# A projection stage in which the new tokens' matrix products run in four column groups beside the first prompt tile's

## The chip, the cores and the metric

The kernel runs on one core of one Trainium2 chip. The core has five engines that run their own instruction lists and wait for each other through semaphores: TensorE (PE, matrix products into PSUM), VectorE (DVE), ScalarE (ACT), GpSimd (POOL) and SyncE (SP, which here only issues transfers). The metric is the time of one execution on the device in microseconds. The kernels of a comparison run on the same chip, and the median of the runs counts.

## The reference, cut to what matters

One layer of a decoder computes two things side by side: 1024 prompt tokens and 8 new tokens with 4096 cached positions each. Only its first stage matters here, the projection, and one piece of the attention of the new tokens that is computed meanwhile:

```python
q = p[..., :OFF_KV].reshape(B, T, NSA_HEADS, HEAD_DIM)          # p = rms_norm(x, g_attn) @ w_in
q = rope(rms_norm(q, g_q), pos)
k = rope(rms_norm(kv[:, :, :, 0], g_k[:, None, :]), pos)
v = kv[:, :, :, 1]
...
z = jnp.einsum('bthd,bshd->bhts', q, k)                         # new tokens against the cached keys of sb
```

`w_in` has 1024 rows and 2840 columns. The products `z` of the new tokens with their cached keys need one chunk of the projection (the sb queries) and 256 pages of 128 keys, which a table names.

## The kernel before, in words

`project` handles nine row tiles: tile 0 is the 8 new tokens, tiles 1 to 8 are 128 prompt rows each. PE turns a tile's `x` (`x_transposes`), multiplies it by six column chunks of `w_in` (`COLS`: five of 512 columns and one of 280), each chunk in eight steps of 128 rows, into one of four PSUM banks (`pp`). ACT saves each chunk with the row's scale into `proj_sb`. When all six are saved, ACT squares the 14 heads, and DVE rotates them (`rotate`): sum of squares, root (on ACT), two scalings, gain, two products with the rotation tables, and the last sum, which writes `roped`. PE then turns the heads in four groups (`head_transposes`, groups 0 and 1, later 2 and 3, since `pt` has two banks), ACT rounds them (`turned_hi`), DVE writes what the rounding left (`turned_lo`), and both are stored. The groups of a tile are handled inside the next tile's products.

Beside it runs the attention piece. SP loads key pages into six buffers (`key_pages`), POOL multiplies each by its query row into four buffers (`key_products`), and DVE sums each product (`reduce`). These sums stand at fixed places of DVE's list, counted by the table `PAGES`: so many pages ahead of each step, and in the column of the rotation the eight that are reduced between its steps (`own`). POOL can run four pages ahead of DVE, no more, and SP six ahead of POOL.

The order on each engine is written out by hand, and so is the order of SP's transfers: the new tokens' rows, the six chunks of `w_in` with the first prompt tile behind the third, the page table, gains and rotation tables, and then key pages with a prompt tile's rows (`load`) between them. The page loads wait until ACT has stored the scaled query rows (`sbq_stored`). A tile's `x` is squared by ACT (`square`) at the head of the tile before, ahead of that tile's first save. At the end of the stage all engines meet, and the next stage starts its own transfers.

Of the kernel before, what the change touches and what calls it, by code (L numbers as in the profile page):

```python
# [22 lines left out]
ALU = mybir.AluOpType  # L23
# [6 lines left out]
NB = 8  # L30
# [74 lines left out]
def project(nc, io, g):  # L105
# [3 lines left out]
    with ExitStack() as ctx:  # L109
# [31 lines left out]
        qb = sb("sb_q_rows", [P, 2, 512])  # L141
        sbq = qb[0:NB, 1, :]
# [13 lines left out]
        multiplied, reduced, rounded = map(sem, ("keys_multiplied", "keys_reduced", "turned_rounded"))  # L156
# [8 lines left out]
        PAGES = [(0, 0, 0, 8)] + [(8, 7, 8, 8)] * TILES  # L165
        FIRST = [[sum(map(sum, PAGES[:n])) + sum(PAGES[n][:k]) for k in range(5)] for n in range(NTILE)]
        pages = lambda n, k: range(FIRST[n][k], FIRST[n][k + 1])

        with nc.Block() as block:
            @block.sync  # L170
            def _(eng):
# [18 lines left out]

                load(0)
                eng.dma_start(gat[:, :], io["g_attn"].rearrange("a (k p) -> p (a k)", p=P), allow_slow_non_contiguous=True).then_inc(gat_loaded, 16)
                wv = io["w_in"][0].rearrange("(k p) n -> p k n", p=P)
                for c, (a, b) in enumerate(COLS):
                    eng.dma_start(w[:, :, a:b], wv[:, :, a:b]).then_inc(w_loaded[c], 16)
                    if c == 2:
                        load(1)
                eng.dma_start(table[:, :], io["page_table"].rearrange("b (o n) -> o (b n)", o=1)).then_inc(table_loaded, 16)
                for h in range(8):
                    eng.dma_start(gqk[:, h, :], io["g_q"][0].partition_broadcast(P)).then_inc(c_loaded, 16)  # L200
                for r in range(3):
                    for j in range(2):
                        eng.dma_start(gqk[:, 8 + 2 * r + j, :], io["g_k"][0, r].partition_broadcast(P)).then_inc(c_loaded, 16)
                eng.dma_start(rot[:, 0], io["c_rot"][TILES].rearrange("p (a e) -> p a e", a=2)).then_inc(c_loaded, 16)
                eng.dma_start(rot[:, 1:NTILE], io["c_rot"][0:TILES].rearrange("n p (a e) -> p n a e", a=2)).then_inc(c_loaded, 16)
                eng.wait_ge(table_loaded, 16)
                eng.wait_ge(sbq_stored, 16)
                for n in range(NTILE):
                    for m in pages(n, 0):
                        key_page(m)  # L210
                    if n + 2 < NTILE:
                        load(n + 2)
                    for k in (1, 2, 3):
                        for m in pages(n, k):
                            key_page(m)
# [9 lines left out]
            def _(eng):  # L225
# [9 lines left out]

                for m in range(NPG):
                    multiply(m)

            @block.scalar
            def _(eng):  # L240
# [12 lines left out]
                def store_rows(n):  # L253
# [14 lines left out]
                    eng.wait_ge(proj_saved, 6 * n + 6)  # L268
# [21 lines left out]
                square(0)  # L290
                for n in range(NTILE):
                    R, u = rows(n), n % 2
                    if n + 1 < NTILE:
                        square(n + 1)
                    for c, (a, b) in enumerate(COLS):
                        if n >= 2 and c == 0:
                            eng.wait_ge(sb_stored, 16 * (n - 1))
                            eng.wait_ge(turned, 4 * (n - 1))
                            eng.wait_ge(roped, n - 1)
                        if c == 0:  # L300
                            eng.wait_ge(x_rstd, n + 1)
                        eng.wait_ge(proj_done, 6 * n + c + 1)
                        eng.activation(pj[0:R, u, a:b], pp[0:R, (6 * n + c) % 4, 0:b - a], ACT.Copy, scale=ss[0:R, u, 1:2]).then_inc(proj_saved, 1)
                        if n == 0 and c == 0:
                            eng.drain()
                            eng.activation(sbq, pj[0:R, u, SBQ0:SBK0], ACT.Copy, scale=SCALE).then_inc(sbq_scaled, 1)
                            eng.wait_ge(sbq_scaled, 1)
                            eng.dma_start(io["sbq_s"], sbq).then_inc(sbq_stored, 16)
# [2064 lines left out]
```

## Time and profile before

| what | value |
|---|---|
| median of 3 runs | 2557.69 us (2557.21 to 2561.19) |
| the profiled execution's own time | 2565.99 us |
| its span, first to last instruction | 2564.4 us |
| granted TensorE clock, mean | 0.926 of full speed |
| busy: PE, DVE, ACT, POOL | 2274.3, 1213.3, 798.7, 712.9 us |
| first transfer of the next stage | 446.09 us |

Durations below come from the one profiled execution. All positions in time are microseconds from the start of its span. A timeline's row gives the start, the length, the engine and line, the operation with what it writes and reads, how many instructions were merged, and in brackets how long the engine had been idle and what it waited for.

### The profile page before, as it was taken

The page shows a single profiled execution, that of the slowest core. Times are in us where ns is not written, and L with a number is a line of the kernel's source. Part 1 is how long each engine was busy: PE and PEld are TensorE (multiplying, and loading weights), DVE is VectorE, ACT ScalarE, POOL GpSimd, SP SyncE. Part 2 cuts the span into 40 slices and gives each one's busy share as a digit, 9 for nine tenths or more (in the row PEclk, how much of TensorE's full clock was granted, in tenths as well). Part 3 has the DMA queues.
Part 4 walks back from the last instruction along what each step waited for, and adds up shares of the span by engine and source line. Part 5 has one row for each costly group of instructions (what it writes and reads, how often), then busy time and mean ns, then how long its engine had stood idle before and what let it go on. Part 6 is the DMA issues. An engine that isn't in the chain of part 4 may idle for free. (4 is left out here: it accounts for less than half of the span.)

```text
span 2564.4 us, 44988 instructions
## 1 busy us (share of the span) xinstructions
PE 2274.3 (89%) x13982; PEld 1856.0 (72%) x13982; DVE 1213.3 (47%) x1851; ACT 798.7 (31%) x1362; POOL 712.9 (28%) x780
## 2 busy tenths in 40 slices
PE   8999994798886768899899889697999999999998
PEld 2444442698883457677766677486999999999998
DVE  1778775233333246566566666663111111145554
ACT  2122221233330035545455555322111111133332
POOL 1998985565523512122122211000000000000000
PEclk9999997599998879878789999898999999999999
DMA  7688886644448463555265523322111111122200
GB/s 261 204 263 266 253 260 207 148 123 115 113 99 245 89 168 105 145 139 138 80 165 145 136 92 99 110 81 91 46 49 45 45 49 45 46 74 75 73 32 26
DMA packets 322185, 317.03 MB, mean 124 GB/s; under 512 B 132354, under 2 KB 230060, under 8 KB 321668
## 3 DMA queue, kind: packets, MB, share of 16 engines
q1 hardware_dynamic: 255124, 240.17, 31.6%
q0 software_dynamic: 18448, 46.72, 7.5%
q10 hardware_dynamic: 48432, 27.93, 3.9%
q8 instruction: 88, 1.44, 0.2%
q14 instruction: 93, 0.76, 0.1%
HBM read 283.00 MB, written 36.44 MB: 125 GB/s over the span
## 5 line engine op out<-in xcount | busy, mean ns | idle before, releaser
L234 POOL TENSOR_TENSOR key_products<-key_pages,sb_q_rows 128x512 f32<-128x512 f32 x256 | 341.0, 1373 | 83.4 <-DMA key_pages<-in_cache_sb_kv 54.9
L382 PE MATMUL pp<-w_in_sb,xT_sb 128*128 128x512 f32 (+3 forms) x864 | 357.8, 575 | 6.3 <-DMA w_in_sb<-in_w_in 6.3
L2084 PE MATMUL pg<-h_turned_hi,w_gu_hi 128*128 128x344 f32 x1056 | 338.2, 320 | 9.9 <-DVE h_turned_lo L2132 9.9
L2086 PE MATMUL pg<-h_turned_hi,w_gu_lo 128*128 128x344 f32 x1056 | 338.1, 320 | 0.0
L2085 PE MATMUL pg<-h_turned_lo,w_gu_hi 128*128 128x344 f32 x1056 | 337.9, 320 | 0.0
L382 PEld LDWEIGHTS pp<-w_in_sb,xT_sb 128*128 128x128 f32 (+1 forms) x864 | 157.5, 184 | 197.4 <-issue 190.2
L2195 POOL DMA_DIRECT2D out_y_prompt<-y_rows x32 | 17.5, 546 | 905.3 <-DVE y_rows L2253 905.3
L1012 POOL TENSOR_SCALAR late<-late 128x128 f32<-128x128 f32 (+3 forms) x64 | 105.3, 1645 | 525.5 <-DVE late L1259 525.4
L2127 DVE TENSOR_TENSOR w_gu_lo<-late,w_gu_hi 128x512 fp32r<-128x512 f32 x88 | 60.9, 692 | 401.9 <-ACT w_gu_hi L2097 401.9
L2213 PE MATMUL py<-w_down_hi,act_hi 128*128 128x256 f32 x704 | 202.6, 288 | 16.6 <-DVE w_down_lo L2270 16.6
L2084 PEld LDWEIGHTS pg<-h_turned_hi,w_gu_hi 128*128 128x128 f32 x1056 | 199.4, 189 | 10.3 <-issue 9.7
L2215 PE MATMUL py<-w_down_hi,act_lo 128*128 128x256 f32 x704 | 202.0, 287 | 0.0
L2214 PE MATMUL py<-w_down_lo,act_hi 128*128 128x256 f32 x704 | 202.0, 287 | 0.0
L2086 PEld LDWEIGHTS pg<-h_turned_hi,w_gu_lo 128*128 128x128 f32 x1056 | 199.4, 189 | 0.0
L543 POOL DMA_DIRECT2D late<-in_cache_nsa_kv x256 | 156.8, 617 | 152.3 <-issue 152.0
L2085 PEld LDWEIGHTS pg<-h_turned_lo,w_gu_hi 128*128 128x128 f32 x1056 | 199.1, 189 | 0.0
L391 DVE TENSOR_REDUCE z_all<-key_products 128x8 f32<-128x512 f32 x256 | 168.5, 681 | 63.5 <-POOL key_products L234 63.4
L2097 ACT ACTIVATE w_gu_hi<-late 128x512 fp32r<-128x512 f32 x88 | 55.7, 633 | 416.1 <-PE pg L2086 410.0
L1255 DVE TENSOR_REDUCE minus_max<-scores 128x1 f32<-128x63 f32 (+4 forms) x192 | 104.1, 542 | 169.8 <-PE scores L1052 150.0
L686 PE MATMUL ph_c<-rows_turned_hi,w_cmp_hi 128*128 128x256 f32 (+1 forms) x544 | 171.0, 314 | 6.2 <-DVE rows_turned_lo L740 6.2
L740 DVE TENSOR_TENSOR rows_turned_lo<-px_c,rows_turned_hi 128x512 fp32r<-128x512 f32 x132 | 90.9, 691 | 173.0 <-ACT rows_turned_hi L800 173.0
L2265 DVE TENSOR_TENSOR act_lo<-swiglu_act,act_hi 128x1408 fp32r<-128x1408 f32 (+1 forms) x72 | 105.9, 1471 | 139.1 <-ACT act_hi L2237 139.1
(297 smaller groups left out, 4757.2 us busy)
## 6 DMA issues: line engine op xcount, KB each, us to landing
key_pages<-in_cache_sb_kv SPq DMA_DIRECT2D x256, 256.0 KB, 3.1
late<-in_cache_sb_kv SPq DMA_DIRECT2D x256, 256.0 KB, 3.0
late<-in_w_gate_up SPq DMA_DIRECT2D x88, 256.0 KB, 2.9
late<-in_cache_nsa_kv POOLq DMA_DIRECT2D x256, 64.0 KB, 2.6
late<-in_cache_nsa_kv SPq DMA_DIRECT2D x256, 64.0 KB, 2.5
late<-in_w_down SPq DMA_DIRECT2D x4, 2816.0 KB, 11.1
w_in_sb<-in_w_in SPq DMA_DIRECT2D x5, 2048.0 KB, 17.3
scratch_T_hi<-turned_hi ACTq DMA_DIRECT2D x8, 896.0 KB
```

What stands on the lines that cost most here:

```text
L234: eng.tensor_tensor(prod[:, m % PR], kr[:, m % KR], qb[:, b % 2], ALU.mult).then_inc(multiplied, 1)
L382: mm = eng.matmul(pp[0:R, m % 4, 0:b - a], xT[:, u, k, 0:R], w[:, k, a:b], start=(k == 0), stop=(k == KT - 1))
L391: eng.tensor_reduce(zd[:, b, :, NPAGE - 1 - p], prod[:, m % PR].rearrange("p (h d) -> p h d", h=NH), AX.X, ALU.add).then_inc(reduced, 1)
L543: eng.dma_start(pg[half:half + 64, h, i // 2, :, r, :], rows).then_inc(rows_loaded[who][h], 16)
L686: eng.matmul(out, w1_hi[:, kk, half, j, :], hi, start=(m == 0), stop=False)
L2084: eng.matmul(pg[:, e, c, 0:CW], w_hi[:, h, j, :], hT_hi[:, k, cols], start=k == 0, stop=False)
L2085: eng.matmul(pg[:, e, c, 0:CW], w_hi[:, h, j, :], hT_lo[:, k, cols], start=False, stop=False)
L2086: mm = eng.matmul(pg[:, e, c, 0:CW], w_lo[:, h, j, :], hT_hi[:, k, cols], start=False, stop=k == KT - 1)
L2213: eng.matmul(out, a_hi[:, h, j, :], wd_hi[:, f, :], start=f == 0, stop=False)
L2214: eng.matmul(out, a_hi[:, h, j, :], wd_lo[:, f, :], start=False, stop=False)
L2215: mm = eng.matmul(out, a_lo[:, h, j, :], wd_hi[:, f, :], start=False, stop=f == NF - 1)
L2265: eng.tensor_tensor(lo, src, hi.bitcast(F32), ALU.subtract).then_inc(a_lo_done, 1)
```

## The change

It changes four things in `project`, all of them order and placing.

The new tokens' products no longer run as a tile of their own. `at` numbers the chunks so that each chunk of tile 0 is followed by the same chunk of tile 1. A chunk of tile 0 is written to four groups of PSUM rows (0, 32, 64 and 96), two of the eight steps to each, and DVE adds the four (`sum_sample`) into `proj_sb`, where ACT scales it in place.

SP loads the first chunk, tile 1, the page table and two more chunks. Then key pages start, with the last three chunks behind pages 2, 5 and 8, tile 2 behind page 10, and each later tile behind the first group of pages of the tile before it. The gains and rotation tables are issued by POOL.

The squares of the heads and the root now stand behind chunk 3's save, as the heads need only chunks 1 to 3, and DVE's rotation stands where chunks 4 and 5 are multiplied. The head groups of the tile before are turned ahead of chunks 1 and 2 and rounded behind their saves (for tile 2 ahead of chunks 2 and 3).

`PAGES` has five columns and other counts: 32 pages in tiles 3 to 7, 40 in tile 8.

```diff
+        PAGES = [(4, 6, 6, 8, 2), (0, 0, 0, 8, 4), (4, 0, 0, 8, 6)] + [(6, 6, 6, 8, 6)] * (TILES - 3)
+        PAGES.append((8, 7, 8, 8, NPG - sum(map(sum, PAGES)) - 31))
-        PAGES = [(0, 0, 0, 8)] + [(8, 7, 8, 8)] * TILES
+        at = lambda n, c: 2 * c + n if n < 2 else 6 * n + c
...
+                load_w(0)
+                load(1)
                 eng.dma_start(table[:, :], io["page_table"].rearrange("b (o n) -> o (b n)", o=1)).then_inc(table_loaded, 16)
+                load_w(1)
+                load_w(2)
                 eng.wait_ge(table_loaded, 16)
                 eng.wait_ge(sbq_stored, 16)
+                for m in range(NPG):
+                    key_page(m)
+                    if m in (2, 5, 8):
+                        load_w(m // 3 + 3)
+                    for n in range(2, NTILE):
+                        if m == (10 if n == 2 else FIRST[n - 1][1]):
+                            load(n)
...
+                    for c in range(6):
+                        save(n, c)
...
+                            if c in (1, 2):
+                                round_turned(n - 1, (0, 1) if c == 1 else (2, 3))
+                            if c == 4:
+                                store_rows(n - 1)
+                        if c == 3:
+                            square_heads(n)
+                            root_heads(n)
...
+                        if n == 0:
+                            r0 = 32 * (k % 4)
+                            mm = eng.matmul(pp[r0:r0 + NB, m % 4, 0:b - a], xTs[:, k, :], w[:, k, a:b], start=k < 4, stop=k >= 4)
...
+                def sum_sample(c):
+                    (a, b), bank = COLS[c], at(0, c) % 4
+                    out = pj[0:NB, 0, a:b]
+                    eng.wait_ge(proj_done, at(0, c) + 1)
+                    eng.tensor_copy(out, pp[0:NB, bank, 0:b - a])
+                    for r in range(1, 4):
+                        eng.drain()
+                        ins = eng.tensor_tensor(out, pp[32 * r:32 * r + NB, bank, 0:b - a], out, ALU.add)
+                    ins.then_inc(summed, 1)
...
+                for n in range(3, NTILE):
+                    reduce_all(n, 0)
+                    save_turned(n - 1, (0, 1))
+                    reduce_all(n, 1)
+                    save_turned(n - 1, (2, 3))
+                    reduce_all(n, 2)
                     if n + 1 < NTILE:
                         save_xT(n + 1)
                     rotate(n)
+                    reduce_all(n, 4)
```

DVE between the rotations of tile 0 and tile 1, in the changed kernel, from the last sum of tile 0's heads (`roped`) to the first sum of squares of tile 1 (`head_ss`); L533 and L536 are the new sum of the four groups:

```order
L503 TENSOR_TENSOR roped<-rot_a,qk_squares 8x896
L533 COPY proj_sb<-pp 8x512
L536 TENSOR_TENSOR proj_sb<-pp,proj_sb 8x512 x3
L460 TENSOR_TENSOR xT_sb<-px,g_attn_col 128x512 x2
L451 TENSOR_REDUCE z_all<-key_products 128x8 x2
L518 TENSOR_SCALAR turned_sample<-pt 128x32
L518 TENSOR_SCALAR turned_sample<-pt 128x16 x5
L472 TENSOR_REDUCE head_ss<-qk_squares 128x14
```

Two pages stand there now, where 23 stood between these two rotations.

DVE between two rotations of prompt tiles, first in the kernel before, then in the changed one (from the third tile on); `z_all` is a page's reduction, `turned_lo` the remainder of the tile before, `xT_sb` the turned rows of the next tile:

```order
L442 TENSOR_TENSOR roped<-rot_a,qk_squares 128x896
L391 TENSOR_REDUCE z_all<-key_products 128x8 x15
L399 TENSOR_TENSOR xT_sb<-px,g_attn_col 128x512 x2
L459 SCALAR_TENSOR_TENSOR turned_lo<-pt,turned_hi 128x512
L459 SCALAR_TENSOR_TENSOR turned_lo<-pt,turned_hi 128x256 x2
L391 TENSOR_REDUCE z_all<-key_products 128x8 x8
L459 SCALAR_TENSOR_TENSOR turned_lo<-pt,turned_hi 128x256 x3
L411 TENSOR_REDUCE head_ss<-qk_squares 128x14
```

```order
L503 TENSOR_TENSOR roped<-rot_a,qk_squares 128x896
L451 TENSOR_REDUCE z_all<-key_products 128x8 x12
L520 SCALAR_TENSOR_TENSOR turned_lo<-pt,turned_hi 128x512
L520 SCALAR_TENSOR_TENSOR turned_lo<-pt,turned_hi 128x256 x2
L451 TENSOR_REDUCE z_all<-key_products 128x8 x6
L520 SCALAR_TENSOR_TENSOR turned_lo<-pt,turned_hi 128x256 x3
L451 TENSOR_REDUCE z_all<-key_products 128x8 x6
L460 TENSOR_TENSOR xT_sb<-px,g_attn_col 128x512 x2
L472 TENSOR_REDUCE head_ss<-qk_squares 128x14
```

The 23 pages in two blocks became 24 in three, the remainders stand behind 12 and 18 of them, and xT moved behind both.

ACT over the same stretch of the changed kernel, from the square of the next tile's rows (L252, L258) to the squares of the heads (L323); L311 is a chunk's save and L294 a rounding:

```order
L252 ACTIVATE squares_sb,ss_sb<-x_sb 128x1024
L258 ACTIVATE ss_sb<-ss_sb,eps 128x1
L311 ACTIVATE proj_sb<-pp,ss_sb 128x512 x2
L294 ACTIVATE turned_hi<-pt 128x512
L294 ACTIVATE turned_hi<-pt 128x256 x2
L311 ACTIVATE proj_sb<-pp,ss_sb 128x512
L294 ACTIVATE turned_hi<-pt 128x256 x3
L311 ACTIVATE proj_sb<-pp,ss_sb 128x280
L323 ACTIVATE qk_squares<-proj_sb 128x512
```

Before, four saves stood between the square of the rows and the first rounding; now two do.

## Rows read from the trace of the kernel before

**Rows 1.** Waits, 0 to 450 us: who waited for whom, total us, times, longest.
```profile
POOL key_products L234 <- DMA key_pages<-in_cache_sb_kv: 54.9, 1, 54.9
...
POOL key_products L234 <- DVE z_all L391: 28.4, 21, 2.4
...
PE pt L361 <- DVE turned_lo L459: 19.7, 8, 3.3
```
**Rows 2.** Timeline of POOL: the first pages, one tile's pages, the last.
```profile
55.50 47.12 POOL L234 TENSOR_TENSOR key_products<-key_pages,sb_q_rows 128x512 f32<-128x512 f32 x35 [54.90 <-DMA key_pages<-in_cache_sb_kv]
...
283.40 2.95 POOL L234 TENSOR_TENSOR key_products<-key_pages,sb_q_rows 128x512 f32<-128x512 f32 x2 [2.37 <-DVE z_all L391]
287.50 6.63 POOL L234 TENSOR_TENSOR key_products<-key_pages,sb_q_rows 128x512 f32<-128x512 f32 x4 [1.16 <-DVE z_all L391]
295.83 31.58 POOL L234 TENSOR_TENSOR key_products<-key_pages,sb_q_rows 128x512 f32<-128x512 f32 x25 [1.69 <-DVE z_all L391]
...
421.63 3.34 POOL L234 TENSOR_TENSOR key_products<-key_pages,sb_q_rows 128x512 f32<-128x512 f32 x2 [1.16 <-DVE z_all L391]
```
**Rows 3.** Timeline of DVE from one rotation's start to the next.
```profile
281.57 1.09 DVE L411 TENSOR_REDUCE head_ss<-qk_squares 128x14 f32<-128x896 f32 x1 [3.75 <-ACT qk_squares L319]
...
296.37 1.68 DVE L442 TENSOR_TENSOR roped<-rot_a,qk_squares 128x896 f32<-128x896 f32 x1
297.97 3.16 DVE L391 TENSOR_REDUCE z_all<-key_products 128x8 f32<-128x512 f32 x5
...
312.73 0.69 DVE L391 TENSOR_REDUCE z_all<-key_products 128x8 f32<-128x512 f32 x1 [0.54 <-POOL key_products L234]
...
314.53 1.34 DVE L459 SCALAR_TENSOR_TENSOR turned_lo<-pt,turned_hi 128x512 fp32r<-128x512 f32 x3
...
326.80 1.09 DVE L411 TENSOR_REDUCE head_ss<-qk_squares 128x14 f32<-128x896 f32 x1 [2.58 <-ACT qk_squares L319]
```
**Rows 4.** Timeline of PE: the first products, and one tile's last groups.
```profile
12.36 26.15 PE L382 MATMUL pp<-w_in_sb,xT_sb 128*8 128x512 f32 x64 [6.31 <-DMA w_in_sb<-in_w_in]
...
315.35 1.22 PE L361 MATMUL pt<-ident,proj_sb 128*128 128x128 f32 x6 [2.67 <-DVE turned_lo L459]
316.36 32.93 PE L382 MATMUL pp<-w_in_sb,xT_sb 128*128 128x512 f32 x80
```
**Rows 5.** Timeline of the stage's end, and the next stage's first transfer.
```profile
427.13 1.27 DVE L391 TENSOR_REDUCE z_all<-key_products 128x8 f32<-128x512 f32 x2
...
431.56 1.54 DVE L459 SCALAR_TENSOR_TENSOR turned_lo<-pt,turned_hi 128x512 fp32r<-128x512 f32 x3 [1.97 <-ACT turned_hi L287]
...
446.09 0.34 SPq L594 DMA_DIRECT2D pe_rows<-in_pe_cmp_k  x1
```
**Rows 6.** Timeline of the last stage: new tokens' products in four groups, their adds.
```profile
2554.25 2.77 PE L2220 MATMUL py<-late,swiglu_act 128*8 128x256 f32 x44
...
2557.57 1.41 DVE L2257 TENSOR_TENSOR y_rows<-py,y_rows 8x256 f32<-8x256 f32 x3
```
**Rows 7.** Timeline of SP: the first query rows, and one tile's x.
```profile
48.66 0.43 SPq L185 DMA_DIRECT2D sb_q_rows<-scratch_sbq_s  x1
...
295.32 0.37 SPq L178 DMA_DIRECT2D x_sb<-in_x_prompt  x1
```
**Rows 8.** Transfers, 0 to 450 us: GB/s in 40 slices of 11.25 us.
```profile
GB/s 195 396 384 135 242 185 209 214 238 172 193 282 245 299 216 273 243 311 210 274 248 330 206 287 236 291 202 274 240 306 173 272 231 320 171 272 237 202 176 200
```
**Rows 9.** Transfers, 158 to 163 us: one x load, KB, us from issue to landing.
```profile
x_sb<-in_x_prompt SPq DMA_DIRECT2D x1, 512.0 KB, 4.3
```
**Rows 10.** Timeline of ACT: a rounding, a save, the square of x.
```profile
316.08 0.94 ACT L287 ACTIVATE turned_hi<-pt 128x256 fp32r<-128x256 f32 x3 [2.67 <-PE pt L361]
324.96 0.69 ACT L303 ACTIVATE proj_sb<-pp,ss_sb 128x512 f32<-128x512 f32 x1 [7.94 <-PE pp L382]
...
330.49 1.06 ACT L245 ACTIVATE squares_sb<-x_sb 128x1024 f32<-128x1024 f32 x1 [2.26 <-issue]
```
**Rows 11.** Windows: us, PE busy (instructions), granted clock, DMA share, GB/s.
```profile
270.30:274.00 3.70, 3.70 (x6) 0.50 0.72 216
```

More of the change, by code:

```diff
@@ L141, in project @@
         qb = sb("sb_q_rows", [P, 2, 512])
+        xTs = sb("x_sample_turned", [P, KT, NB])
         sbq = qb[0:NB, 1, :]
@@ L155, in project @@
         turned, turned_saved, sbq_scaled, sbq_stored = map(sem, ("turned", "turned_saved", "sbq_scaled", "sbq_stored"))
-        multiplied, reduced, rounded = map(sem, ("keys_multiplied", "keys_reduced", "turned_rounded"))
+        multiplied, reduced, rounded, summed = map(sem, ("keys_multiplied", "keys_reduced", "turned_rounded", "sample_summed"))
         PARTS = ([(0, 4, SCALE)], [(0, 2, 1.0), (2, 4, SCALE)], [(0, 2, SCALE), (2, 4, 1.0)], [(0, 2, 1.0)])
@@ L288, in round_turned, with save @@
                         ins.then_inc(rounded, 1)
[L290 to L296, printed above, removed]
+                def save(n, c):
+                    R, u, (a, b) = rows(n), n % 2, COLS[c]
+                    if c == 0:
+                        if n >= 2:
                             eng.wait_ge(sb_stored, 16 * (n - 1))
@@ L362, in head_transposes, with product @@
                         mm.then_inc(turned, 1)
-                for n in range(NTILE):
-                    R, u = rows(n), n % 2
-                    x_transposes(n) if n == 0 else None
-                    for c, (a, b) in enumerate(COLS):
-                        m = 6 * n + c
-                        if c == 0:
-                            eng.wait_ge(x_ready, 2 * n + 2)
+                def product(n, c):
+                    R, u, (a, b), m = rows(n), n % 2, COLS[c], at(n, c)
+                    if c == 0:
+                        eng.wait_ge(x_ready, 2 * n + 2)
+                    if n == 0:
+                        eng.wait_ge(w_loaded[c], 16)
+                    if m >= 4:
+                        eng.wait_ge(proj_saved, m - 3)
+                    for k in range(KT):
+                        if n == 0:
+                            r0 = 32 * (k % 4)
+                            mm = eng.matmul(pp[r0:r0 + NB, m % 4, 0:b - a], xTs[:, k, :], w[:, k, a:b], start=k < 4, stop=k >= 4)
+                        else:
+                            mm = eng.matmul(pp[0:R, m % 4, 0:b - a], xT[:, u, k, 0:R], w[:, k, a:b], start=(k == 0), stop=(k == KT - 1))
+                    mm.then_inc(proj_done, 1)
@@ new lines, in _ @@
+                x_transposes(0)
+                for c in range(6):
+                    product(0, c)
+                    if c == 0:
+                        x_transposes(1)
+                    if c == 5:
+                        x_transposes(2)
+                    product(1, c)
+                for n in range(2, NTILE):
+                    for c in range(6):
+                        if n == 2:
+                            if c == 0:
+                                head_transposes(0, range(4))
+                            if c in (2, 3):
+                                head_transposes(1, (0, 1) if c == 2 else (2, 3))
+                        elif c in (1, 2):
+                            head_transposes(n - 1, (0, 1) if c == 1 else (2, 3))
@@ L381, in _ @@
-                        for k in range(KT):
-                            mm = eng.matmul(pp[0:R, m % 4, 0:b - a], xT[:, u, k, 0:R], w[:, k, a:b], start=(k == 0), stop=(k == KT - 1))
-                        mm.then_inc(proj_done, 1)
+                        product(n, c)
                 head_transposes(TILES, range(4))
```

143 lines of the change are left out of this document (86 added, 57 removed).

## The prediction

> **What bounds the kernel now.** I read the page first, then the waits of the projection stage, the timelines of its engines over one tile, and last its start and its end. The change touches only this stage, the first 446 us, so everything behind it is taken to move as a block. The waits [rows 1] show three engines close to their limits: POOL idles 54.9 us until the first key page and 28.4 us more, in 21 pieces, for VectorE (DVE); TensorE (PE) waits 19.7 us for the rounded-off remainders `turned_lo`, in 8 pieces, one a prompt tile. No single engine is the bound; a loop is. The timelines show it. POOL multiplies 256 pages from 55.50 to 424.97 [rows 2], with only four product buffers ahead of DVE's reductions, so it stands whenever DVE does four pages' worth of something else. DVE [rows 3] rotates heads for 16.5 us (281.57 to 298.05, eight pages inside), reduces 15 pages, five quickly (3.16 us) and ten at POOL's pace ((312.73+0.69-301.13)/10 = 1.23 us each), and only then writes the remainder (314.53) for which PE stands at 315.35 [rows 4]. PE's last product then ends the tile, the squares follow, and the next rotation starts at 326.80, 45.2 us after this one. POOL's own part of that is 41.2 us for 31 pages plus 1.16 and 1.69 us inside the rotation [rows 2]: 44.1.
>
> The last page is reduced at 428.40 (427.13 + 1.27); the next stage starts at 446.09, 17.7 us later, 14.5 us after the last tile's remainders begin at 431.56 [rows 5].
>
> **The change part by part.** Times below are those of the changed kernel, worked out.
>
> *Column groups.* The new tokens' 96 matrix instructions come 0.41 us apart (26.15/64) [rows 4], 0.429 at full length, 38 us in all. Nothing in this stage shows four groups at once, but the last stage does it in the same number format with 8 rows [rows 6]: 44 instructions of 256 columns in 2.77 us, 63 ns each, against 205 ns for half of a 512-column one here. So 512 columns cost 0.126 us, a chunk 2.0 us, and the tile some 11 us: 27 us less on PE. The price is on DVE: a copy and three adds for each chunk. The last stage's adds of 256 columns take 0.47 us each (1.41/3) [rows 6]; 512 columns lie between that and twice that, and I take 0.74, so 3.0 us a chunk.
>
> *Start of the pages.* The first chunk's product starts at 12.4 [rows 4], at half clock, and ends at 16.2; sums to 19.2; save, scale and store issue to 21.3; landed about 24 (an estimate). From the issue of the query rows to POOL's first page took 48.66 to 55.50 [rows 2, 7], so POOL starts at 31 and not 55.5. Bounds: 28, if nothing is ahead in the queue, and 34, if the 16 constants' loads that POOL now issues slow the first weights by 3 us. POOL has no page before that, so its issuing is covered; with that cover gone, 16 issues at the 0.43 us of the query rows' [rows 7] would cost 7 us.
>
> *Weights behind pages.* At 0.39 MB a us [rows 8], the three first chunks, x, constants, eleven pages and the three later chunks (16.3 MB, of which 2.2 have moved by 11.25) are through at 47.5. So the sixteenth page is reduced at 57.5, where DVE's list lets it sum chunk five, until 60.5. PE has that chunk ready at about 52, so pages bind here, and PE's saved time is not used.
>
> *From there to rotation 2.* Rotation 0 runs from 60.5 to 77.5. Only behind it stands the sum of chunk six (80.5), for which ScalarE (ACT) and so tile 1's last save wait; with two saves, x squared and the heads squared (0.7+0.7+1.5+1.1 and gaps), rotation 1 starts at 84.8 and ends at 101.6. PE has idled from about 69 to 84. DVE's next item is tile 1's remainder, which needs transposes (1.2), a product (7.0), its save and rounding (1.5): 10 us behind the rotation. POOL fills its buffers and stands. The second remainder comes 7 us after that, behind a 280-column product. Then four pages and xT: rotation 2 starts at 124 with 42 pages reduced. With four more products waiting that is 46 at 124; before, at its mean of 369.5/256 = 1.44 us a page, 46 products are done at 122. So the 24.5 us are gone, used up by three rotations within 80 us. Rotation 2 started at 281.57 - 3x45.2 = 146 there: the tiles are 22 us ahead, and the pages level. Bounds: 120 and 127.
>
> *The tile.* Let r be the end of a rotation. The loop holds 32 pages where it held 31; at POOL's pace that is 44.1+1.23 = 45.3 us. But x is loaded later: its load stands behind the seventh page of the tile that squares it, and the issue of that page waits until the tile's first page is multiplied. At r six pages of the tile before are not reduced, of which four are multiplied, so that product ends two to three pages on, at r+4.2; from such an end to the x issue took 1.2 us (294.13 to 295.32), and the load lands 4.3 later [rows 2, 7, 9]: r+9.7. On ACT the square of x now stands ahead of chunk 0's and 1's saves and of the rounding: 1.06 and about 0.45 for its sum and root, two saves at 0.75 apart, and a rounding of 0.6 [rows 10], r+13.4. DVE arrives for the remainder at r+11.7 and waits. PE resumes 0.8 later, having idled since about r+8.2, takes 1.0 for transposes, then product 2. Its clock: behind one such wait the row shows 0.50 of full speed, which is 1.2 of 2.4 GHz, for 3.7 us [rows 11], and behind the wait of 2.67 us the product took 8.6 us (316.36 to its save at 324.96) instead of 6.9 [rows 4, 10]. I take 8.9. Save and rounding (1.5): the second remainder starts at r+25.7, where DVE stood since r+19.1 and POOL since r+23.4, its buffers full. Then 1.1 for the remainder, four quick pages, two at POOL's pace after it restarts (r+30.7), xT 1.3: the next rotation starts at r+32.0, and the loop takes 48.5. Bounds: 45.4, if the x load hides and POOL alone sets the pace, and 49.7, if the load lands 1.2 us later behind stores.
>
> That row gives the clock loss of a product as 1.7 us. The Trainium skill (TensorE: Matmul & The Clock Gate, Part 1) has it that an idle array falls to half rate and gets full rate back only by sustained work; if the whole product ran at 1.2 GHz, an estimate by the page alone, it would take 13.7 us and the sum below would be 5x4.8 = 24 us more. The row here says 8.6 and not 13.7, so I keep it.
>
> *The end.* The last tile has 14 pages before its first remainder and 15 before its rotation: 16.5+14.2+18.4 = 49.1 from rotation 7 to 8 (no x there). Then 16.5, and nine pages behind the rotation (3.1+4x1.23 = 8.0), since POOL is still multiplying. The remainders follow the last page, so the stage ends 14.6 after it, not 17.7.
>
> *Sum.* 124 + 5x48.5 + 49.1 + 16.5 + 8.0 = 440.1 for the last page (428.4 before), +14.6 = 454.7 for the stage, against 446.1: 8.6 us later. The profiled execution took 2565.99 (span 2564.4), 8.3 above the median of 2557.69; I take that difference as spread and carry it along, so such an execution would take 2574.6, and the median is 2557.7 + 8.6 = 2566.3.
>
> **Rivals.**
> *The lead is kept (faster).* If x lands in time, the loop goes at POOL's pace, 45.4: the stage ends at 124+227+49.1+24.5+14.6 = 439.2, 6.9 earlier: 2550.8; with rotation 2 at 120, 2546.8. For it: DVE arrives at r+11.7 anyway, so only 1.7 us of lateness need to vanish, and the stall on PE is worth only what exceeds POOL's four buffers. Against it: the second remainder is late even then. It decides below a loop of 46.8 us.
> *A draw.* x lands 1 us sooner, the clock costs 1 us: loop 46.8, 2557.7.
> *Groups that do not overlap.* Each chunk of the new tokens takes 6.9 again: chunk five is ready at 76 and not 52, rotation 0 starts 18 us later: 2584. The rows of the last stage speak against it.
>
> **How the numbers follow.** A measurement here tells 0.2% (5.1 us) from no change. Forecast 0.52 (2561 to 2574), the lead kept 0.22 (2545 to 2553), a draw 0.22, no overlap 0.04. Rotation 2 is uncertain by 3.5 us either way, five loops by 6 upward and 15 downward. The range 2547 to 2576 leaves out about 0.06 below and 0.1 above. Faster 0.22; within 0.2%, 0.24 (the draw and a little of the forecast's low end); slower 0.54.
>
> **What would show it.** Right: POOL's first page near 31; PE idle for about 14 us ahead of tile 2; rotation 2 near 124; rotations 48 to 49 us apart from then on; ACT's x square in tiles 3 to 7 ended by its DMA; PE waiting 5 to 6 us for `turned_lo` in each; the last page reduced near 440 and the next stage at 455. Wrong: rotations 45 to 46 us apart, the x load landed before ACT asks for it, rotation 0 before 55, or the new tokens' products spaced 0.43 us.

## The result, and the profile after

The changed kernel takes 2591.11 us (median of 4 runs, 2586.11 to 2592.07), the kernel before 2559.44 on the same chip: ratio 1.0114, 95% interval 1.0090 to 1.0138. It is slower, as forecast, but by 31.7 us and not 8.6, and outside the range. Its profiled execution took 2590.96 (span 2589.3).

The projection stage is 41.9 us longer, against the 8.6 of the prediction. Three timelines of the changed kernel show its start (PE, POOL, SP):

```profile
32.92 3.60 PE L419 MATMUL pp<-w_in_sb,x_sample_turned 128*8 128x512 f32 x16 [26.89 <-DMA w_in_sb<-in_w_in]
...
49.69 1.90 PE L419 MATMUL pp<-w_in_sb,x_sample_turned 128*8 128x512 f32 x16
```
```profile
3.65 4.44 POOL L237 DMA_DIRECT2D g_qk_sb<-in_g_q  x8 [3.06 <-POOLq L2399]
8.08 3.17 POOL L240 DMA_DIRECT2D g_qk_sb<-in_g_k  x6
...
49.92 3.78 POOL L234 TENSOR_TENSOR key_products<-key_pages,sb_q_rows 128x512 f32<-128x512 f32 x3 [37.23 <-DMA key_pages<-in_cache_sb_kv]
```
```profile
45.52 0.35 SPq L189 DMA_DIRECT2D sb_q_rows<-scratch_sbq_s  x1
...
488.01 0.34 SPq L689 DMA_DIRECT2D pe_rows<-in_pe_cmp_k  x1
```
The first product starts at 32.92 where [rows 4] had 12.36, and all of the wait is for the weights. POOL's first page comes at 49.92: 5.6 us earlier than in [rows 2], not 24.5. The next stage's first transfer is at 488.01, for 446.09 in [rows 5]; this mark is used below. The column groups themselves do what was forecast: 16 instructions in 1.90 us (2.0 forecast).

DVE's timeline has the first rotations, and the waits of 0 to 490 us (total, times, longest) answer to [rows 1]:

```profile
85.37 1.06 DVE L472 TENSOR_REDUCE head_ss<-qk_squares 8x14 f32<-8x896 f32 x1
...
108.84 1.09 DVE L472 TENSOR_REDUCE head_ss<-qk_squares 128x14 f32<-128x896 f32 x1 [0.40 <-ACT qk_squares L325]
...
147.59 1.08 DVE L472 TENSOR_REDUCE head_ss<-qk_squares 128x14 f32<-128x896 f32 x1
```
```profile
ACT squares_sb L252 <- DMA x_sb<-in_x_prompt: 104.8, 6, 18.5
DVE turned_lo L520 <- ACT turned_hi L294: 69.3, 14, 9.3
POOL key_products L234 <- DVE z_all L451: 63.6, 27, 10.2
PE pt L405 <- DVE turned_lo L520: 51.1, 8, 7.7
POOL key_products L234 <- DMA key_pages<-in_cache_sb_kv: 49.9, 6, 37.2
```
Rotations 0, 1 and 2 start at 85.4, 108.8 and 147.6 (forecast 60.5, 84.8 and 124), and rotation 7 at 398.39, so the five tiles between take 50.2 us each (forecast 48.5; 45.1 before, 146.28 to 371.77). ACT waits for x in tiles 3 to 7, as forecast, and in tile 2, and PE's eight waits for `turned_lo` are 6.4 us on the mean (5 to 6 forecast).

### The profile page after: what moved, and what is told of

The parts are those of the page before. It is cut to its first block and busy times, and to the rows that moved or that the text cites. A ratio compares the mean times of both kernels' runs of the same rounds, so it can differ in the third digit from the quotient of the medians.

```text
span 2589.3 us, 45030 instructions
## 1 busy us (share of the span) xinstructions
PE 2232.3 (86%) x13982; PEld 1834.5 (71%) x13982; DVE 1229.0 (47%) x1875; ACT 796.9 (31%) x1362; POOL 727.7 (28%) x796
## 5 line engine op out<-in xcount | busy, mean ns | idle before, releaser
L421 PE MATMUL pp<-w_in_sb,xT_sb 128*128 128x512 f32 (+1 forms) x768 | 325.5, 583 | 2.7 <-DVE xT_sb L460 2.7
L421 PEld LDWEIGHTS pp<-w_in_sb,xT_sb 128*128 128x128 f32 x768 | 150.6, 199 | 164.2 <-issue 154.8
```

Of the source, the lines that this page charges most:

```text
L421: mm = eng.matmul(pp[0:R, m % 4, 0:b - a], xT[:, u, k, 0:R], w[:, k, a:b], start=(k == 0), stop=(k == KT - 1))
```

## The experiments

Theory: two causes, A, the sixteen constants' loads, which now run beside the first weights, and B, x landing late in each tile. All edits are to the changed kernel unless the kernel before is named. "Stage" is the next stage's first transfer in the profiled execution (488.0 changed, 446.1 before); a ratio is to the kernel before on the same chip, whose median was 2556.7 in the first four runs, 2557.2 in the next four, then 2561.4, 2558.8 and 2561.8.

| run | first product | first page | rotation 0 | stage | time | ratio (95%) |
|---|---|---|---|---|---|---|
| 1 constants on SP | 12.3 | 46.6 | 78.8 | 482.5 | 2592.8 | 1.0139 (1.0109 to 1.0170) |
| 2 before, constants on POOL | 33.0 | 64.8 | 76.6 | 464.7 | 2578.1 | 1.0087 (1.0051 to 1.0123) |
| 3 x early | 32.6 | 49.1 | 85.9 | 470.3 | 2583.1 | 1.0101 (1.0070 to 1.0132) |
| 4 = 1 + 3 | 12.4 | 46.3 | 78.8 | 463.1 | 2570.4 | 1.0051 (1.0023 to 1.0079) |
| 5 = 3, constants on ACT late | 12.3 | 28.2 | 79.5 | 461.0 | 2573.3 | 1.0062 (1.0031 to 1.0093) |
| 6 = 3, constants on ACT first | 22.2 | 43.8 | 79.8 | 461.4 | 2573.3 | 1.0072 (1.0042 to 1.0102) |
| 7 = 5, weights ahead of pages | 12.2 | 45.6 | 75.4 | 458.0 | 2571.2 | 1.0045 (1.0014 to 1.0076) |
| 8 = 5, no groups | 12.2 | 29.1 | 77.5 | 460.4 | 2574.0 | 1.0068 (1.0035 to 1.0102) |
| 9 = 3, no constants | 12.0 | 28.3 | 64.9 | 448.2 | 2563.3 | 1.0008 (0.9980 to 1.0037) |
| 10 = 3, few constants | 11.9 | 29.4 | 66.0 | 448.9 | 2560.9 | 1.0003 (0.9979 to 1.0027) |
| 11 = 9, no groups | 12.3 | 28.6 | 67.5 | 457.6 | 2565.6 | 1.0033 (1.0006 to 1.0060) |
| 12 before, few constants | 12.2 | 46.3 | 55.2 | 443.3 | 2554.0 | 0.9980 (0.9955 to 1.0006) |
| 13 few constants, x late | 12.2 | 29.5 | 64.8 | 466.1 | 2575.1 | 1.0063 (1.0036 to 1.0089) |
| 14 = 10, rounding first | 12.3 | 29.3 | 66.1 | 438.4 | 2542.7 | 0.9938 (0.9911 to 0.9966) |
| 15 rounding first alone | 32.3 | 48.9 | 84.9 | 474.2 | 2579.4 | 1.0072 (1.0045 to 1.0099) |
| 16 = 3, constants of own rows | 13.8 | 30.5 | 66.5 | 451.2 | 2567.1 | 1.0008 (0.9982 to 1.0035) |

**Run 1**, the sixteen loads moved from POOL's function to SP's, behind `load_w(2)`:

> The changed kernel with one edit: the sixteen constants' loads go back from POOL's queue to SP's, behind the third weight chunk. Theory A (these loads, running beside the first chunk of the weights, hold it back: its product started at 32.9 us instead of 12.4): the first product starts at 12 to 14, and since SP now issues the sixteen loads ahead of the query rows (14 us in the kernel before), POOL's first page comes at 36 to 42 instead of 49.9. The next stage's first transfer comes 8 to 14 us earlier than 488.0, at 474 to 480, and the time is 2577 to 2583 if the rest moves as a block. Rival (the chunk is late because x and the page table follow it, or because three chunks run at once): the first product stays at 28 or later and the time at 2588 to 2594.

The first product is back at 12.3, so A holds for the first chunk. But the time did not move, the stage mark came 5.5 us earlier and not 8 to 14, and the first page came at 46.6, not 36 to 42. SP's timeline and its waits tell why: ACT had issued the store of the query rows at 20.53, and SP went on only here:

```profile
36.32 2.18 SPq L189 DMA_DIRECT2D sb_q_rows<-scratch_sbq_s  x1
```
```profile
SPq L215 <- DMA scratch_sbq_s<-sb_q_rows: 11.6, 1, 11.6
```
In run 9, without the constants, it goes on at 24.04. The delay had moved on to what was beside the constants next.

**Run 2**, the same loads in the kernel before, moved to POOL's function ahead of its pages:

> The kernel before with one edit: the sixteen constants' loads move from SP's queue to POOL's, ahead of its pages. Theory A: the first product starts near 33 instead of 12.4, the first key page comes 5 to 15 us later than 55.5 (SP saves 14 us of issuing, the weights lose 20), and the time rises by 5 to 15 us, to 2563 to 2573. Rival (the loads on POOL are harmless): the first product stays at 12 to 14, the first page comes up to 14 us earlier and the time is 2543 to 2558.

That one part alone makes the kernel before 18.6 us later at the stage mark and 21.4 in the time, more than the 5 to 15 expected. A stands.

**Run 3**:
```diff
-                        if m == (10 if n == 2 else FIRST[n - 1][1]):
+                        if m == (10 if n == 2 else FIRST[n - 1][1] - 16):
```


> The changed kernel with one edit: each x load from tile 3 on is issued 16 pages earlier (half a tile). Theory B (the loop is longer because x lands late and ScalarE squares it ahead of the saves and the rounding): ScalarE's waits for x fall from 104.8 us in all to under 10, rotations come 45 to 47 us apart instead of 50.1, the next stage's first transfer comes 15 to 30 us earlier than 488.0, and the time is 2563 to 2578 if the rest moves as a block. Rival (the rounding one product later and the 32 pages a tile set the loop whatever x does): the waits for x are gone, but rotations stay 49 us or more apart, and the time is 2584 to 2592.

ACT's waits for x are gone, rotations are 46.6 us apart (147.97 to 380.76), the stage ends 17.7 earlier: B holds. The time, measured against the kernel before on the same chip, fell by 5 us only, from 31.7 above it to 26.5; the step on the rest that moves as a block, in the next section, has the reason.

**Run 4**, both:

> The changed kernel with both edits: the constants' loads back on SP's queue behind the third chunk, and x loads from tile 3 on 16 pages earlier. If theories A and B hold and add up: the first product at 12 to 14, rotations 45 to 47 us apart, the next stage's first transfer at 446 to 460, and 2550 to 2567, so level with the kernel before or a little faster. If only A holds: 2576 to 2583. If only B holds: 2563 to 2578.

The sum expected of both did not come out: the stage is at 463.1, and the time lies where B alone was expected, since run 1's constants still cost the start. At the stage mark the two edits do add up: 5.5 and 17.7 us alone, 24.9 together.

**Run 5**, run 3 with the constants' loads in ACT's function behind `save(1, 0)`; **run 6**, as ACT's first instructions:

> The changed kernel with x loads from tile 3 on 16 pages earlier, and the sixteen constants' loads issued by ScalarE behind its second save (about 30 us) instead of by POOL at the start. With them on SP's queue the store of the query rows, issued at 20.55, let SP go on only at 36.41. Theory C (the store landed late because the constants, 0.94 MB in small rows, were ahead of it): now the query rows are issued at 24 to 27, POOL's first page comes at 30 to 35 as the prediction had it, rotation 0 starts at 62 to 69, the next stage's first transfer comes at 446 to 454 and the time is 2552 to 2563. Rival (the two weight chunks alone hold the store back, or the constants hold back the pages instead): first page at 40 or later, next stage at 458 to 464, time 2566 to 2572.

> The changed kernel with x loads from tile 3 on 16 pages earlier, and the sixteen constants' loads issued by ScalarE as its first instructions instead of by POOL. Theory D (it is POOL's own queue that holds the weights back, its packets taking far longer than the others: 55.2% of the engines' time for 0.94 MB from 3 to 33 us): on ScalarE's queue the constants are through in some 5 us, the first product starts at 14 to 19, and the next stage comes 8 to 16 us earlier than the 470.3 of the run with early x alone, the time at 2567 to 2576. Rival (small rows beside the first chunk cost the same from any queue): the first product stays at 28 to 34 and the time at 2580 to 2587.

Run 5 starts its pages at 28.2, earlier than the prediction's 31, and yet rotation 0 is at 79.5. Windows of that run (us; busy of PE, PEld, DVE, ACT, POOL; clock; DMA share; GB/s):

```profile
30.00:35.00 5.00, 5.00 (x24) 1.85 (x17) 3.02 (x5) 0.65 (x1) 2.13 (x2) 1.00 0.92 315
35.00:40.00 5.00, 5.00 (x25) 1.67 (x23) 2.19 (x4) 0.00 (x0) 1.75 (x2) 1.00 0.43 78
40.00:45.00 5.00, 5.00 (x19) 2.09 (x12) 3.93 (x6) 0.00 (x0) 2.07 (x2) 1.00 0.85 228
45.00:50.00 5.00, 2.65 (x7) 0.87 (x5) 0.00 (x0) 0.00 (x0) 0.00 (x0) 1.00 0.65 156
```
The same stretch of run 9, without the constants:

```profile
35.00:40.00 5.00, 5.00 (x24) 1.58 (x23) 1.48 (x3) 0.69 (x1) 2.59 (x3) 1.00 1.02 371
40.00:45.00 5.00, 5.00 (x13) 2.15 (x12) 3.37 (x6) 0.72 (x1) 1.14 (x1) 1.00 1.06 395
45.00:50.00 5.00, 5.00 (x31) 2.82 (x30) 2.07 (x3) 0.69 (x1) 3.73 (x3) 1.00 1.05 392
```
With the constants in flight the core moves 78 to 228 GB/s from 35 to 50 us, and 371 to 395 without them: now pages and the fourth and fifth chunks are late. So theory C was right on the store and the first page and wrong on what follows; its rival that the constants hold back the pages instead fits the stage (461.0).

In run 6 the first product, at 22.2, fell between the two theories: from ACT's queue the first chunk loses half as much as from POOL's. The stage (8.9 us earlier than in run 3) and the time lie where theory D put them, but not for its reason, since the delay goes on behind the chunk: the first page is 15.5 us behind run 9's, rotation 0 14.9.

**Run 7**, run 5 with chunks 3 to 5 loaded behind `load_w(2)`; **run 8**, run 5 with eight plain steps into rows 0 to 7, `sum_sample` gone:

> As the run with early x and with the constants issued by ScalarE behind its second save, and one more edit: the three later weight chunks are loaded right behind the third, ahead of the key pages, as in the kernel before. By the prediction's own step (pages and chunks share 0.39 MB a us, so the chunks ahead of the pages shift the first page by 5.1 MB / 0.39 = 13 us and bring chunk five earlier, while sixteen pages bind rotation 0): first page 8 to 13 us later, rotation 0 as much later or up to 6 us less, since POOL then no longer waits for pages between the chunks (three waits of about 4 us); time 0 to 10 us longer than without this edit. Rival (the interleaving costs more than it brings): rotation 0 and the time the same or up to 6 us earlier.

> As the run with early x and with the constants issued by ScalarE behind its second save, but without the column groups: each chunk of the new tokens runs its eight matrix steps one behind the other over eight rows, ScalarE saves from PSUM, and VectorE's copy and adds are gone. PE has some 27 us more to do up to tile 1's end (six times 6.9 or 3.7 for 2.0 or 1.1), VectorE 17 us less. If PE binds rotation 0 there (the prediction's rival: chunk five ready at 76, rotation 0 18 us later), the next stage comes 10 to 18 us later than with the groups, and so does the time. If pages bind it (the prediction's step), VectorE's 3 us a chunk are saved and the next stage comes 0 to 6 us earlier or no more than 4 later.

In run 7 the first page comes 17.4 us later and rotation 0 still 4.1 earlier, so its rival was right: the interleaving costs more than it brings. Run 8 came out as expected if pages bind rotation 0. Both change the stage mark by 3 us or less: while the constants hold the start, neither the order of chunks and pages nor the groups matter much.

**Run 9**:
```diff
-                for h in range(8):
-                    eng.dma_start(gqk[:, h, :], io["g_q"][0].partition_broadcast(P)).then_inc(c_loaded, 16)
...
+                eng.memset(gqk[:, :, :], 1.0).then_inc(c_loaded, 1)
+                eng.memset(rot[:, :, :, :], 0.5).then_inc(c_loaded, 1)
```


> The changed kernel with x loads from tile 3 on 16 pages earlier, and without the sixteen constants' loads: POOL fills both tiles with fixed numbers at the start, so the head weights and the rotation angles are left out of the result. Theory E (wherever the constants run they hold up what runs beside them for 15 to 20 us: the first chunk, then the query rows' store, then pages and chunk five): first page at 26 to 31, rotation 0 starts at 58 to 66 as the prediction had it (60.5) instead of 78.8 to 85.9, rotation 2 at 120 to 128, the next stage's first transfer at 440 to 448, time 2546 to 2558. Rival F (0.39 MB a us is not reached with pages and chunks in turn, or SP's own issuing and six page buffers bind): rotation 0 at 72 or later, next stage at 454 to 462, time 2565 to 2573.

Theory E holds for the start: rotation 0 at 64.9, rotation 2 at 125.7, both in their bounds, and the stage 22.1 us earlier than in run 3, 0.2 past its bound. The time, 2563.3, missed its 2546 to 2558; the stage still ends 2.1 us behind the kernel before.

**Run 10**:
```diff
+                eng.dma_start(gsm[:, 0, :], io["g_q"][0].partition_broadcast(P)).then_inc(g_loaded, 16)
+                for r in range(3):
+                    eng.dma_start(gsm[:, 1 + r, :], io["g_k"][0, r].partition_broadcast(P)).then_inc(g_loaded, 16)
...
+                for r, a, e in ((0, 0, 8), (1, 8, 10), (2, 10, 12), (3, 12, 14)):
+                    eng.tensor_copy(gqk[:, a:e, :], gsm[:, r:r + 1, :].broadcast_to([P, e - a, HD])).then_inc(g_spread, 1)
```


> The changed kernel with x loads from tile 3 on 16 pages earlier, and with the constants in fewer packets: each of the four head weight rows is loaded once (512 packets of 256 bytes where it was 1792) and spread over the heads by POOL before its first page, SP issues these and the new tokens' angles behind the third chunk, and the prompt's angles (0.5 MB) behind page 12. By theory E the cost goes with the packets in the way: first page at 30 to 36, rotation 0 at 63 to 72, next stage at 444 to 454, time 2550 to 2564. If the bytes and not the packets cost (0.16 MB for 0.94 MB ahead of the pages), rotation 0 at 60 to 65. Rival F: rotation 0 at 75 or later, time 2566 or more.

The cost of the constants is gone but for 0.7 us (448.9 for run 9's 448.2); POOL's four copies take 1.32 us, before its first page.

**Run 11**, run 9 without the groups:

> As the run without constants' loads, but without the column groups: eight matrix steps one behind the other, ScalarE saves from PSUM, no copy and adds. With the start no longer set by transfers, this prices the groups. By the prediction's step (PE would have chunk five only at 76): rotation 0 10 to 18 us later than with the groups, next stage and time as much later. If pages still bind rotation 0: no difference beyond 4 us, as between the two runs with constants (460.4 for 461.0).

With the start no longer held by transfers, the groups and their sums together are worth 9.4 us at the stage mark, a little less than expected; the times, 2565.6 and 2563.3, do not differ beyond their intervals. Rotation 0 is only 2.6 us later without them, where 10 to 18 were expected: the edit also takes away the sum of chunk five that stood ahead of it. Rotation 1 (98.2 for 88.7) is 9.5 later.

**Run 12**, run 10's loads and copies in the kernel before, at the loads' old place:

> The kernel before with one edit: the constants in fewer packets (four head weight rows loaded once and spread by POOL, both loads of angles as before, all on SP's queue at the old place). By theory E the kernel before pays part of this too (0.135 GB per ms in the slice from 33.75 to 45 us): the first page comes at 42 to 50 instead of 55.5; rotation 0 stands behind PE's last chunk at 53 and starts no earlier than 55, but has pages ready, so the next stage comes 2 to 8 us earlier than 446.1 and the time is 2549 to 2556. Rival (PE alone binds the start): first page earlier, next stage within 1 us of 446.

First page 9.2 us and stage 2.8 us earlier: the kernel before paid for them too, mostly under PE's first products (rotation 0 stays at 55.2). In time it is the same within the interval.

**Run 13**, run 10 with x as late as in the change:

> The changed kernel with the constants in fewer packets, as in the run with early x and few constants, but with the x loads where the change put them. If the two causes add up: rotation 0 at 64 to 69, rotations 49 to 51 us apart from rotation 2 on, the next stage's first transfer at 463 to 469 (488.0 less the 21.4 us between 470.3 and 448.9). If the late x only matters because the start is late, or the other way round: 449 to 458.

The causes add up: 488.0 with both, 470.3 without the late x, 466.1 without the constants, 448.9 without either.

**Run 14**, run 10, and **run 15**, the changed kernel, with the rounding ahead of the save:
```diff
                     for c in range(6):
+                        if c in ((2, 3) if n == 2 else (1, 2)):
+                            round_turned(n - 1, (0, 1) if c == (2 if n == 2 else 1) else (2, 3))
                         save(n, c)
...
-                                round_turned(n - 1, (0, 1) if c == 1 else (2, 3))
```


> The run with early x and few constants, with one more edit: ScalarE rounds the turned heads ahead of the save of the product behind their transposes, not behind it. Theory G (this order makes VectorE and PE wait for each other and takes the lead back): VectorE's waits for turned_hi fall from 38.8 us to under 15, PE's for turned_lo from 34.9 to under 15, rotations come 44.5 to 45.5 us apart instead of 46.3, rotation 2 some 5 us earlier, the next stage at 434 to 444 instead of 448.9, time 2544 to 2556. Rival (POOL's pace sets the tile): the waits fall, but rotations stay 46 us or more apart, and the next stage comes at 445 to 449.

> The changed kernel with the rounding ahead of the save as its one edit; x stays late, the constants stay on POOL. By theory G, together with the late x, which still stands ahead of the saves on ScalarE: rotations 47 to 49 us apart instead of 50.1, next stage at 474 to 483 instead of 488.0, time 6 to 14 us less than the changed kernel's. Rival (rounding hidden or POOL's pace): no more than 3 us earlier.

One wait of run 10, then waits of run 14, 0 to 500 us, and DVE and PE in one of run 14's tiles:

```profile
DVE turned_lo L525 <- ACT turned_hi L298: 38.8, 9, 9.3
```
```profile
POOL key_products L242 <- DVE z_all L453: 39.1, 23, 3.9
PE pt L407 <- DVE turned_lo L523: 26.4, 7, 6.6
...
DVE turned_lo L523 <- ACT turned_hi L298: 6.8, 3, 4.2
```
```profile
193.01 0.69 DVE L453 TENSOR_REDUCE z_all<-key_products 128x8 f32<-128x512 f32 x1 [0.54 <-POOL key_products L242]
193.61 1.34 DVE L523 SCALAR_TENSOR_TENSOR turned_lo<-pt,turned_hi 128x512 fp32r<-128x512 f32 x3
...
194.44 1.34 PE L407 MATMUL pt<-ident,proj_sb 128*128 128x128 f32 x6 [4.28 <-DVE turned_lo L523]
```
DVE hardly waits for the rounding any more (6.8 us for 38.8 in run 10). PE's wait fell less than expected (26.4, under 15 expected), since the remainder now stands behind DVE's pages, which go at POOL's pace. Rotations are 45.2 us apart (120.22 to 346.09) and the stage ends 10.5 us earlier: theory G. Run 14 beats both kernels: 0.6% faster than the kernel before. In run 15 the same edit alone brings 13.9 us.

**Run 16**, run 3 with each of the 128 reads of each head weight load (fourteen loads) taking a row of its own:
```diff
-                    eng.dma_start(gqk[:, h, :], io["g_q"][0].partition_broadcast(P)).then_inc(c_loaded, 16)
+                    eng.dma_start(gqk[:, h, :], io["c_rot"][h % (TILES + 1), :, 0:HD]).then_inc(c_loaded, 16)
```


> The run with early x alone, with one more edit: the fourteen head weight loads on POOL's queue read 128 different rows of 256 bytes of the angles each, where they read one row 128 times (so the head weights, and what hangs on them, are wrong numbers). Theory H (reading the same row again and again is what is slow): the first product starts at 13 to 20 instead of 32.6, POOL's first page comes at 32 to 40, the next stage at 452 to 462 instead of 470.3. Rival (the number of small packets costs): first product at 29 to 34, next stage at 468 to 472, time 2580 to 2587.

Transfers from 3 to 33 us: GB/s in 40 slices, the two queues (packets, MB, share of the engines; q0 is POOL's, and run 3's is not through at 33 us), and the chunks' time from issue to landing; run 3 first, then run 16:

```profile
GB/s 0 44 4 37 55 142 235 350 363 194 164 101 33 77 36 49 85 44 60 76 68 139 145 57 128 137 41 82 63 93 210 232 161 227 260 287 254 268 367 350
...
q0 software_dynamic: 582, 0.91, 54.3%
q1 hardware_dynamic: 2604, 3.38, 37.7%
...
w_in_sb<-in_w_in SPq DMA_DIRECT2D x3, 2048.0 KB, 35.7
```
```profile
GB/s 0 44 19 145 317 360 352 388 402 352 328 333 371 372 337 339 352 371 347 330 303 336 393 390 393 391 393 396 390 393 393 390 229 175 227 208 156 224 272 263
...
q1 hardware_dynamic: 5044, 8.07, 80.0%
q0 software_dynamic: 624, 1.05, 10.9%
...
w_in_sb<-in_w_in SPq DMA_DIRECT2D x3, 2048.0 KB, 17.4
```
The same loads, as many and as small, from the same queue: the first product is at 13.8, the first page and the stage mark come a little earlier than expected (30.5 and 451.2), and run 3's rates of 33 to 145 GB/s become 300 to 400, up to 27 us. So it is neither the bytes, nor the number of reads, nor POOL's queue: it is that the 1792 reads (14 loads, 128 partitions) go to the same four rows. Whether it has to be the same row, or the same small piece of memory is enough, the run does not tell. Nor does each such read cost the same: in the kernel before 442 packets under 512 bytes move from 36.9 to 39.0 us, and the next 430 take from there to 44.4; in run 10, with 512 reads of these four rows, 616 such packets move from 22.5 to 24.5. How the loss grows with their number is not shown.

The Trainium skill (DMA: Bandwidth & Descriptors, Why small descriptors are slow) gives a 256-byte descriptor 27% overhead. No run here shows that figure by itself; run 16, whose loads read 256 bytes at a time too, puts the first product 1.4 us off (13.8 for 12.4).

## Why the prediction failed, step by step

**Column groups: right.** 1.90 us a chunk for 2.0 (the first, straight behind the wait, 3.60, where the prediction's half clock had 3.8), sums 2.9 for 3.0. The rival that they do not overlap fell.

**Start of the pages: failed.** "34, if the 16 constants' loads that POOL now issues slow the first weights by 3 us" was the upper bound; they slowed them by 20.6 (32.92 for 12.36). Without them the first page comes at 28.3 to 29.4, where 31 was forecast.

**Weights behind pages: failed.** The step counted the constants (1.05 MB) at 0.39 MB a us with the rest, "through at 47.5". Run 5 has the first page at 28.2 and still loses 19 us up to rotation 0 (79.5 for 60.5); run 9, without the constants, has 64.9. So the constants cost 14.6 us there, and the step was also short by itself: in run 9 the first page is 2.7 us earlier than forecast and rotation 0 4.4 later. The working does not show how the sixteenth page comes from 47.5 to 57.5, so which part was short stays open. The trace of before had shown what such loads do: [rows 8] has 135 GB/s in the fourth slice, and a finer view of 28 to 46 us there has 8 to 39 GB/s from 37.5 to 45 us, with hardly a DMA engine busy and little but the constants in flight:

```profile
DMA  9999999999999999999981000000001000000122
GB/s 405 382 400 391 391 387 401 401 392 396 396 387 387 400 391 391 391 391 400 372 230 27 23 22 14 13 22 19 22 16 24 23 21 8 17 19 18 39 59 64
```
I priced the move by POOL's issuing and not by what these loads did to the transfers.

**From there to rotation 2: right.** Rotation 0 to 1 took 23.5 (24.3 forecast), 1 to 2 38.8 (39.2); PE idled 15.2 us in two waits (10.61 and 4.58; 14 forecast). Rotation 2 was 23.6 late, all of it from the start; in runs 9 and 10 it is at 125.7 and 126.6, and in run 13, with x as late as in the change, at 127.0, at the end of the bounds of 120 to 127. That the forecast is met so closely there is partly luck: in run 9 the 4.4 us that rotation 0 is late shrink to 1.7, since the two tiles take 60.9 us for 63.5.

**The tile: mechanism right, size low.** 50.2 us for 48.5. The mis-sized term is x. ACT and SP in one tile, whose rotation ends at 265.31:

```profile
271.72 0.37 SPq L182 DMA_DIRECT2D x_sb<-in_x_prompt  x1
...
276.57 1.06 ACT L252 ACTIVATE squares_sb<-x_sb 128x1024 f32<-128x1024 f32 x1 [16.50 <-DMA x_sb<-in_x_prompt]
...
279.83 1.35 DVE L520 SCALAR_TENSOR_TENSOR turned_lo<-pt,turned_hi 128x512 fp32r<-128x512 f32 x3 [2.85 <-ACT turned_hi L294]
280.67 1.51 PE L405 MATMUL pt<-ident,proj_sb 128*128 128x128 f32 x6 [6.72 <-DVE turned_lo L520]
...
291.23 1.09 DVE L520 SCALAR_TENSOR_TENSOR turned_lo<-pt,turned_hi 128x256 fp32r<-128x256 f32 x3 [6.09 <-ACT turned_hi L294]
```
x is issued at r+6.4 and squared at r+11.3, where r+5.4 and r+9.7 were forecast; the second remainder starts at r+25.9 (forecast r+25.7), since the product behind the wait took 7.9 us (281.97 to its save at 289.90) and not 8.9. This tile is the shortest of the five (48.9). In the other four x is squared at r+11.3 to r+12.3. Over all five the first remainder starts at r+14.9 on the mean (forecast r+13.4), the second follows 12.3 us later, as forecast, and a rotation takes 16.8 us for 16.5: these 1.5 and 0.3 are the 1.7 us a tile. So the product was sized right on the mean, and x was not. The 13.7 us of a whole product at half rate were the prediction's own reading of the clock rule: the Trainium skill (TensorE: Matmul & The Clock Gate, Part 1) has the full rate come back with sustained work, and the rows of 8.6 and 7.9 us, against 6.9 at full rate, agree with that.

**The end: right.** Rotation 7 to 8 took 50.1 (49.1), from there to the stage mark 39.6 (39.1 by the prediction's own sum). So the stage's miss of 33.3 us is 23.6 of start, 8.3 of five tiles, 1.0 and 0.4 of the end.

**"The rest moves as a block": in the medians, not in one execution.** The profiled spans differ by 24.9 us, the stage marks by 41.9; the prompt attention took 658.0 us instead of 673.1 (first to last start of its first products: 957.1 to 1615.1, and 916.8 to 1589.9), at a granted clock of 0.90 instead of 0.88 over 680 us from its start. Over all 18 profiles the part from the stage mark to the end lies between 2101 and 2123 us, with no clear trend in the mark: single executions of the kernel before went from 2543.8 to 2573.4 in one series. Why the clock of that stage differs between executions stays open. In the medians the time follows the mark: for 13 of the 17 kernels, the changed one and the sixteen runs, the differences of the two from the kernel before agree within 5 us (run 3: 24.2 at the mark, 26.5 in the time). The changed kernel itself is the furthest off, 41.9 at the mark and 31.7 in the time. So of the 33.3 us by which the stage missed, 10.2 do not show in the time, which made the forecast of the time look better than its stage was; run 3's small gain in time has the same source.

**The rival "lead kept"** put the stage's end at 439.2 if x is in time. That was not enough (run 3: 470.3, run 10: 448.9). It took the constants out of the way, x early and the rounding ahead of the save: run 14, 438.4. The last was named in the working ("the square of x now stands ahead ... of the rounding") and the late second remainder stood there as what speaks against this rival, but the order of rounding and save was not taken as a cause of its own: even with x in time the rounding waits a product too long.

## What to carry to other kernels

A row that several loads read again for every partition is better loaded once and spread by an idle engine, as in run 10; before such loads are moved, look in narrow slices at what the transfers beside it do. When a chain between engines is reordered, what waits for a product should not be put behind its save if it doesn't need it. Judge a change to one stage at the mark where the next begins, since the stages behind scatter by more than many changes bring.

## What was not expected of the hardware

Fourteen loads of 32 KB, each one 256-byte row read 128 times, hold up what runs beside them whichever queue issues them. While they were in flight the core moved 33 to 145 GB/s from POOL's queue (run 3, 11 to 25 us), 103 to 279 from ACT's (run 6, 8 to 25 us), and 8 to 39 from SP's, with little beside them (the kernel before, 37.5 to 45 us), where other slices of the same traces have about 390. With rows of their own they put the first product off by 1.4 us and no more. Four column groups bring sixteen 512-column steps in fp32 into 1.90 us, 0.119 each, where one after the other they come 0.43 us apart.
